# Gated recurrence in 64-wide blocks, GpSimd's products on VectorE, and head norm weights applied at the transposed copies

**Profiler page.** The page is one execution under the profiler, slowest core; times in us unless marked ns, Lnnn a source line. Parts: engine busy times, 40 slices in busy tenths (PEclk is TensorE's granted clock), DMA queues, the critical chain, the costliest instruction groups (busy, mean ns, idle before and its releaser), DMA issues.

```text
span 2885.2 us, 40050 instructions
## 1 busy us (share of the span) xinstructions
PE 2706.9 (94%) x16152; PEld 1978.2 (69%) x16152; DVE 1523.7 (53%) x1940; ACT 921.5 (32%) x1035; POOL 254.8 (9%) x294
## 2 busy tenths in 40 slices
PE   8999999999899999998899999999975899999998
PEld 8896444444775444444887888878864788898787
DVE  7876111111773111111777656676599665577755
ACT  4533111110541111110544443454331354353442
POOL 2000000000000000000020000226055000012000
PEclk9999999999999999999999999999987899999999
DMA  9305999999739999999833555355530355542550
GB/s 323 114 1 196 420 421 422 422 422 418 249 115 370 421 422 422 422 422 411 258 100 121 189 189 154 117 178 188 179 98 1 132 177 188 160 146 74 190 190 15
DMA packets 261834, 681.92 MB, mean 236 GB/s; under 512 B 10984, under 2 KB 183280, under 8 KB 211008
## 3 DMA queue, kind: packets, MB, share of 16 engines
q1 hardware_dynamic: 255520, 652.37, 60.5%
q0 software_dynamic: 6176, 27.60, 2.8%
HBM read 678.88 MB, written 1.05 MB: 236 GB/s over the span
## 4 chain that ended last, share of the span: by engine, by line
PE 68%; DVE 15%; SPq 10%; DMA 4%; issue 2%; ACT 2%; DVEq 0%; ACTq 0%
PE psum L649 11%; PE psum L1844 10%; SPq L1794 9%; PE psum L665 7%; PE psum L392 7%; PE psum L376 6%; PE psum L650 6%; PE psum L1869 4%; DMA ring<-moe_w 4%; PE psum L1827 3%; PE psum L315 3%; DVE ring_r L344 2%; PE psum L2449 2%; PE psum L1880 1%; DVE scratch L937 1%
## 5 line engine op out<-in xcount | busy, mean ns | idle before, releaser
L649 PE MATMUL psum<-scratch_r,scratch_r 128*128 128x512 f32 x1408 | 498.3, 398 | 0.1
L650 PE MATMUL psum<-scratch_r,ring_r 128*128 128x256 f32 x1408 | 395.0, 281 | 0.0
L1844 PE MATMUL psum<-ring,scratch 128*64 128x512 f32 x1424 | 317.1, 594 | 14.1 <-DMA ring<-moe_w 13.9
L649 PEld LDWEIGHTS psum<-scratch_r,scratch_r 128*128 128x128 f32 x1408 | 264.4, 188 | 67.5 <-DVE scratch_r L492 2.8
L705 DVE TENSOR_TENSOR ring_r<-ring,scratch_r 128x2048 fp32r<-128x2048 f32 x132 | 295.9, 2294 | 21.9 <-ACT scratch_r L698 21.6
L2043 DVE SCALAR_TENSOR_TENSOR hT_r<-psum,small,hT_r 128x512 fp32r<-128x512 f32 x66 | 46.5, 747 | 453.1 <-ACT hT_r L1982 453.1
L650 PEld LDWEIGHTS psum<-scratch_r,ring_r 128*128 128x128 f32 x1408 | 265.8, 189 | 1.4
L698 ACT CAST scratch_r<-ring 128x2048 fp32r<-128x2048 f32 x132 | 246.9, 1913 | 57.8 <-PE psum L665 57.7
L1844 PEld LDWEIGHTS psum<-ring,scratch 128*64 128x64 f32 x1424 | 101.8, 137 | 209.0 <-issue 206.3
L344 DVE TENSOR_TENSOR ring_r<-ring,scratch_r 128x2048 fp32r<-128x2048 f32 x88 | 208.2, 2375 | 64.5 <-ACT scratch_r L339 62.7
L665 PE MATMUL psum<-scratch_r 128*128 128x512 f32 x704 | 218.9, 392 | 2.4 <-DVE scratch_r L747 2.4
(11 more groups left out here) (544 smaller groups left out, 4156.7 us busy)
## 6 DMA issues: line engine op xcount, KB each, us to landing
ring<-moe_w SPq DMA_DIRECT2D x264, 1024.0 KB, 25.3
scratch<-moe_w SPq DMA_DIRECT2D x120, 1024.0 KB, 25.6
ring<-ffn_w_gate_up SPq DMA_DIRECT2D x88, 1024.0 KB, 5.1
ring<-ffn_w_down SPq DMA_DIRECT2D x44, 1024.0 KB, 4.9
ring<-hgrn_w_in SPq DMA_DIRECT2D x32, 1024.0 KB, 5.7
ring<-a_w_in SPq DMA_DIRECT2D x16, 1024.0 KB, 13.1
ring<-mlstm_w_in SPq DMA_DIRECT2D x12, 1024.0 KB, 5.3
ring<-kv_w SPq DMA_DIRECT2D x8, 1024.0 KB, 12.2
```

The source lines that it names most:

```text
L649: pe.matmul(bank, w[0][:, j, fc], both[:, :, j, :], start=(j == 0), stop=False)
L650: mm = pe.matmul(bank[:, 0:T], w[1][:, j, fc], both[:, 0, j, :], start=False, stop=(j == KT - 1))
L1844: mm = pe.matmul(psum[c, k, :], xg[:, j, c], ws[x][:, i, k, :], start=(j == 0), stop=(j == KT - 1))
```

**Old kernel.**

| | value |
|---|---|
| time, median of 3 runs | 2887.25 us (2885.67 to 2889.5) |
| the profiled execution's own time | 2886.76 us |
| its span in the profile | 2885.2 us |
| TensorE matmul busy (PE) | 2706.9 us, 94% |
| TensorE weight load busy (PEld) | 1978.2 us, 69% |
| VectorE busy (DVE) | 1523.7 us, 53% |
| ScalarE busy (ACT) | 921.5 us, 32% |
| GpSimd busy (POOL) | 254.8 us, 9% |
| mean granted TensorE clock | 0.973 of full |

**Computes.**

```python
def _hgrn2_mixer(x, w_in, norm_w, w_out, lb):
    ...
    q, f, v, g = jnp.split(x @ w_in, 4, axis=-1)
    ...
    k = (1.0 - lb) * jax.nn.sigmoid(-f)
    q = jax.nn.silu(q.astype(jnp.float32))
    ...
    def step(s_prev, inp):
        qb, kb, vb, lfb = inp
        b = jnp.cumsum(lfb, axis=2)
        diff = b[:, :, :, None, :] - b[:, :, None, :, :]
        decay = jnp.exp(jnp.where(mask[:, :, None], diff, -jnp.inf))
        att = jnp.einsum('bhtd,bhsd,bhtsd->bhts', qb, kb, decay)
        o = jnp.einsum('bhts,bhse->bhte', att, vb) + jnp.einsum('bhtd,bhde->bhte', qb * jnp.exp(b), s_prev)
        ...
    o = _head_rmsnorm(_from_chunks(oc), norm_w.astype(jnp.float32))
    o = o.reshape(bsz, seq, D_MODEL) * jax.nn.silu(g.astype(jnp.float32))
    return o.astype(x.dtype) @ w_out
```

**Modification.** In the gated recurrence the diagonal product and the levels 1 to 32 no longer multiply whole 128x128 tiles: each tile gives its two 64x64 diagonal blocks, one written to PSUM partitions 0 to 63 and one to 64 to 127, so that a level fills two PSUM banks instead of four and VectorE copies half as many columns. Level 64 gives its one off-diagonal block. The x10 product moves ahead of level 64. GpSimd's products by q become VectorE's. The gate is multiplied in when the sum over v leaves PSUM, and the square for the norm is taken from PSUM. In all mixers with a head norm the weight becomes a per-partition scale of the copies that empty the transposes; "dn" and "ml" multiply their gate ahead of the norm's scale, and GpSimd no longer multiplies weight into gate.

```diff
-        dn_norm_w = sb("dn_norm_w", [P, HD])
-        da_norm_w = sb("da_norm_w", [P, HD])
-        hg_norm_w = sb("hg_norm_w", [P, 2, HD])
+        norm_w = sb("norm_w", [P, 4])
+        NORM_W = {"dn": 0, "da": 1, "hg0": 2, "hg1": 3}
...
+        def head_gate_dve(dve, o, t, gate):
+
+            x = tile_of(o, t)
+            dve.tensor_tensor(x, x, tile_of(gate, t), ALU.mult).then_inc(dve_step, 1)
+            dve.wait_ge(dve_step, dve_steps.next())
+
+        def head_scale_dve(dve, key, o, t, scale=1.0):
 
             v, st, hs, nth = dve, st_h, slice(t * H, (t + 1) * H), HEAD_NORM[key] - TT + t + 1
             dve.wait_ge(sem("head_rms"), nth)
@@ -967,12 +972,7 @@
                 v.tensor_scalar(st[:, 2, hs], st[:, 2, hs], scale, None, ALU.mult).then_inc(dve_step, 1)
                 dve.wait_ge(dve_step, dve_steps.next())
             x = tile_of(o, t)
-            v.tensor_tensor(heads(x), heads(x), bc(st[:, 2, hs], [P, H, HD]), ALU.mult).then_inc(dve_step, 1)
-            dve.wait_ge(dve_step, dve_steps.next())
-            if gate is not None:
-                v.tensor_tensor(x, x, tile_of(gate, t), ALU.mult).then_inc(sem("head_normed"), 1)
-            else:
-                v.tensor_tensor(heads(x), heads(x), w.unsqueeze(1).broadcast_to([P, H, HD]), ALU.mult).then_inc(sem("head_normed"), 1)
+            v.tensor_tensor(heads(x), heads(x), bc(st[:, 2, hs], [P, H, HD]), ALU.mult).then_inc(sem("head_normed"), 1)
             dve.wait_ge(sem("head_normed"), nth)
...
-        def weigh_gate(pool, gate, w):
-
-            pool.tensor_tensor(gate.rearrange("p (a n) -> p a n", n=HD), gate.rearrange("p (a n) -> p a n", n=HD),
-                               w.unsqueeze(1).broadcast_to([P, 2 * H, HD]), ALU.mult).then_inc(sem("gate_weighted"), 1)
+        def norm_weight(key):
+            return norm_w[:, NORM_W[key]:NORM_W[key] + 1]
...
+                hi, x = o_parts(key, t)[0][:, 4 * q:4 * q + 4, :], bank_of(key, "oT", 2 * t + q).rearrange("p (c n) -> p c n", c=4)
+                if key in NORM_W:
+                    act.activation(hi, x, ACT.Copy, scale=norm_weight(key)).then_inc(sem("o_high"), 1)
+                else:
+                    act.copy(hi, x).then_inc(sem("o_high"), 1)
...
+                x = bank_of(key, "oT", 2 * t + q).rearrange("p (c n) -> p c n", c=4)
+                if key in NORM_W:
+                    dve.scalar_tensor_tensor(out=lo, in0=x, scalar=norm_weight(key), in1=hi, op0=ALU.mult, op1=ALU.subtract)\
+                        .then_inc(sem("o_low"), 1)
+                else:
+                    dve.tensor_tensor(lo, x, hi, ALU.subtract).then_inc(sem("o_low"), 1)
...
+            dve.wait_ge(sem("dn_z"), 1)
+            head_gate_dve(dve, o_dn, 0, zs)
+            head_scale_dve(dve, "dn", o_dn, 0)
...
-            weigh_gate(pool, zs, dn_norm_w[:, :])
...
-            head_scale_dve(dve, "da", da_o, 0, None, da_norm_w[:, :], scale=1.0 - LAM_INIT)
+            head_scale_dve(dve, "da", da_o, 0, scale=1.0 - LAM_INIT)
...
+        HG_SIDE = P // 2
+        HG_IN_SIDE = N_LV - 1
+        HG_ORDER = [*range(HG_IN_SIDE), N_LV, N_LV - 1]
+        side_ident = small[:, 384:384 + HG_SIDE]
+        side_level = small[:, 448:448 + HG_IN_SIDE * HG_SIDE // 2].bitcast(BF16).rearrange("p (n c) -> p n c", n=HG_IN_SIDE)
+        upper, lower = slice(0, HG_SIDE), slice(HG_SIDE, P)
+        hg_sides = m16(hg_AT)[:, :, upper]
+
+        def in_sides(x):
+            return x.rearrange("p (m n) -> p m n", n=HG_SIDE)
...
+            t += ahead[:1] + tiles_of("d", 2, "dve") + ahead[1:]
+            for i, n in enumerate(HG_ORDER):
+                t += [("lv", 2 * n + b, "dve") for b in range(2)] if n < N_LV else tiles_of("x10", 2, "act")
+                t += [(name, u, "act") for name, u in HG_BETWEEN[i:i + 1]]
...
-            for g in range(4):
-                pe.wait_ge(*bank_free(key, "d", g))
-                bank = bank_of(key, "d", g)
-                for c in range(4):
-                    m = 4 * g + c
-                    mm = e.matmul(bank[:, c * P:(c + 1) * P], k16[:, m, :], q16[:, m, :], start=True, stop=True)
+            def products(bank, x, y, b, pairs):
+
+                for c in range(H):
+                    for rows_, cols_ in pairs:
+                        mm = e.matmul(in_sides(bank)[rows_, c, :], x[:, H * b + c, rows_], y[:, H * b + c, cols_], start=True, stop=True)
                 mm.then_inc(psum_ready, 1)
+
+            for b in range(2):
+                pe.wait_ge(*bank_free(key, "d", b))
+                products(bank_of(key, "d", b), k16, q16, b, ((upper, upper), (lower, lower)))
             for unit in HG_AHEAD[1:]:
                 project(*unit)
-            for n in range(N_LV + 1):
-                pe.wait_ge(sem("hg_wq"), (N_LV + 1) * o + n + 1)
-                pe.wait_ge(sem("hg_wk"), (N_LV + 1) * o + n + 1)
+            for i, n in enumerate(HG_ORDER):
+                pe.wait_ge(sem("hg_wq"), (N_LV + 1) * o + i + 1)
+                pe.wait_ge(sem("hg_wk"), (N_LV + 1) * o + i + 1)
                 if n < N_LV:
-                    W16 = m16(hg_W[n % 2])
-                    for g in range(4):
-                        pe.wait_ge(*bank_free(key, "lv", 4 * n + g))
-                        bank = bank_of(key, "lv", 4 * n + g)
-                        for c in range(4):
-                            m = 4 * g + c
-                            mm = e.matmul(bank[:, c * P:(c + 1) * P], W16[:, m, :], W16[:, m, :], start=True, stop=True)
-                        mm.then_inc(psum_ready, 1)
-                    for unit in HG_BETWEEN[n:n + 1]:
-                        project(*unit)
+                    W16 = m16(hg_W[i % 2])
+                    for b in range(2):
+                        pe.wait_ge(*bank_free(key, "lv", 2 * n + b))
+                        products(bank_of(key, "lv", 2 * n + b), W16, W16, b,
+                                 ((upper, upper), (lower, lower)) if n < HG_IN_SIDE else ((upper, lower),))
                 else:
-                    W8 = heads(hg_W[n % 2])
+                    W8 = heads(hg_W[i % 2])
...
+                for unit in HG_BETWEEN[i:i + 1]:
+                    project(*unit)
...
+            mixer_end_pe(pe, key, hg_o, 2, HG_LN[o] + 1, apart=True)
...
-                head_square_act(act, hg_o, hg_tmp, t, taken(key, "o", 2 * t + 1))
+                act.wait_ge(*taken(key, "o", 2 * t + 1))
+                bank = jobs.banks[jobs.of[key, "o", 2 * t]]
+                a.activation(tile_of(hg_tmp, t), psum[:, bank:bank + 2, :].rearrange("p b n -> p (b n)"), ACT.Square).then_inc(sem("head_square"), 1)
...
-        def hg_pool(pool, o):
-
-            g = pool
-            for n in range(N_LV + 1):
-                pool.wait_ge(sem("hg_exp"), (N_LV + 1) * o + n + 1)
-                if n == 0:
-                    pool.wait_ge(*taken(f"hg{o}", "q", 3))
-                m = 1 << n
-                w, q = (x.rearrange("p (b f r) -> p b f r", f=2, r=m)[:, :, 1, :] for x in (hg_W[n % 2], hg_q))
-                g.tensor_tensor(w, w, q, ALU.mult).then_inc(sem("hg_wq"), 1)
-                pool.wait_ge(sem("hg_wq"), done("hg_wq"))
-                if n == 4:
-                    pool.wait_ge(*taken(f"hg{o}", "g", 3))
-                    weigh_gate(pool, hg_g, hg_norm_w[:, o, :])
...
+            for s in (upper, lower):
+                v.tensor_copy(side_level[s, :, :], level[s, 0:HG_IN_SIDE, s]).then_inc(dve_step, 1)
+                dve.wait_ge(dve_step, dve_steps.next())
...
-            def k_part(n):
-
-                m = 1 << n
-                dve.wait_ge(sem("hg_exp"), (N_LV + 1) * o + n + 1)
-                w, k = (x.rearrange("p (b f r) -> p b f r", f=2, r=m)[:, :, 0, :] for x in (hg_W[n % 2], hg_k))
+            def parts(i):
+
+                m = 1 << HG_ORDER[i]
+                dve.wait_ge(sem("hg_exp"), (N_LV + 1) * o + i + 1)
+                w, k = (x.rearrange("p (b f r) -> p b f r", f=2, r=m)[:, :, 0, :] for x in (hg_W[i % 2], hg_k))
                 v.tensor_tensor(w, w, k, ALU.mult).then_inc(sem("hg_wk"), 1)
                 dve.wait_ge(sem("hg_wk"), done("hg_wk"))
+                w, q = (x.rearrange("p (b f r) -> p b f r", f=2, r=m)[:, :, 1, :] for x in (hg_W[i % 2], hg_q))
+                v.tensor_tensor(w, w, q, ALU.mult).then_inc(sem("hg_wq"), 1)
+                dve.wait_ge(sem("hg_wq"), done("hg_wq"))
 
             A16 = m16(hg_AT)
             dve.wait_ge(psum_ready, job(key, "q", 3))
             exponents(0)
-            for g in range(4):
-                dve.wait_ge(psum_ready, job(key, "d", g))
-                bank = bank_of(key, "d", g)
-                v.tensor_tensor(A16[:, 4 * g:4 * g + 4, :], bank.rearrange("p (c n) -> p c n", c=4),
-                                          ident[:, :].unsqueeze(1).broadcast_to([P, 4, P]), ALU.mult).then_inc(dve_took, 1)
+            for b in range(2):
+                dve.wait_ge(psum_ready, job(key, "d", b))
```

(123 more changed lines are left out.)

6 lines of the change are left out of this document (removed).

**Outcome.** The edit saved 0.87% of the run time.

The changed kernel takes 2863.76 us (median of 4 runs, 2859.17 to 2864.38) against 2888.38 us for the kernel before (4 runs, 2885.67 to 2889.54): ratio 0.9913, 95% interval 0.9895 to 0.993. That is 24.6 us less; 2860 us was forecast, with 2845 to 2876 us as the range. The profiled execution after is the fastest of its four, 2859.17 us, with a span of 2857.6 us, so the two traces differ by 27.6 us, some 3 us more than the medians.

A forecast was written before the change was run, and what follows sets the result against it. TensorE was taken to bound the gated recurrence; cheaper products, gaps and the gate, less end and set-up losses, gave about 12.5 us in each of two recurrences, plus about 2.5 us in three other mixers: 2860 us, range 2845 to 2876.

The forecast's parts named there:

- The price of a level: Gated recurrence: a level's 64-wide products fall from 3.81 us to about 2.2 us, between 1.9 and 2.7.
- TensorE bounds the levels: Gated recurrence: TensorE still bounds after the change; VectorE needs about 6.5 us of a cycle of about 9 us.
- the sum of 13 us: Each recurrence, diagonal product and six levels: 11 us saved by cheaper products and about 2 us by the gaps.
- the gaps: Waits of TensorE at some levels, such as 1.66 us, about 3 us in one recurrence; about 2 us saved.
- VectorE with GpSimd's products: Strongest opposing case: small matmuls do not overlap, VectorE bounds, a level takes 13 us instead of 11; 2911 us; slower 0.06.
- the move of GpSimd's products buys little by itself: Gated recurrence levels: GpSimd's product by q (2.88 us) is over before the projection unit ends, so moving it gains little.
- The end of the recurrence: Each recurrence's end gives back 1 us, as x10 and level 64 wait one after the other for VectorE's products.
- The head norms: Gate's 1.22 us ahead of the recurrence's transposes goes away; the other three mixers together gain about 2.5 us.
- the three other mixers: Head norms outside the recurrences: a multiply lost or hidden behind the root ahead of the transposes, about 2.5 us together.
- tails: Ends of the two recurrences, where x10 and level 64 wait for VectorE: 1 us given back in each.
- set-up loss: Set-up copies in each gated recurrence, forecast to cost about 0.5 us.

**Why the prediction was right, and where it was off.**

**Main cause.** The kernel is faster because the level products of the gated recurrence are written as pairs of 64-wide matmuls into the two column halves of the array, in turn, and the two of a pair run at once: in the trace the records of a level start in pairs, 7 ns apart. A level fell from 3.81 (or 3.73) to 2.08 us of TensorE's time, and TensorE was the engine that set the pace. With full 128x128 tiles put back and all else kept as changed, the kernel took 2879.33 us, a ratio of 0.9975 to the kernel before instead of 0.9913: about 18 of the 25 us. With the 64-wide products kept and only their order changed, so that neighbours no longer alternate between the halves, a level took 3.41 us and the kernel 2876.62 us, a ratio of 0.9964. From one level to the next it was then 10.44 us, hardly less than the 10.48 us with full tiles, against 9.12 us with alternation. So what makes a level cheap is the alternation; half-size matmuls by themselves are worth next to nothing, since there are twice as many.

The other parts of the change, each taken back alone or made alone, were worth about 7 us (the products by q back on GpSimd: 2870.92 us) and 7.5 us (the new head norms alone in the kernel before: 2879.64 us). These shares add to more than 25 us, since what one part is worth depends on the others.

**The price of a level, forecast 2.2 us, was right (2.08 us).** It was taken from the experts' matmuls of 64 stationary columns, at 0.22 us a record against 0.46 us at 128 columns. The Trainium skill, page "TensorEngine Tiling (Array Packing)", section "Key Properties", says that different tiles of the array can load weights and multiply in parallel, and its section "Theoretical Speedup" gives up to 2x for a dimension of 64. The traces agree: 3.73/2.08 = 1.8.

**That TensorE bounds the levels, before and after, was right, and the sum of 13 us for it came out by two errors that cancel.** The diagonal product and six levels with their projection units were to save 11 us in each recurrence by the cheaper products and 2 us by the gaps; 13.3 and 14.0 us were measured. The kernel with full tiles put back, which has no gaps, tells the two apart: it needs 73.4 us for this stretch, the kernel before 77.0 and 77.7 us, the kernel after 63.7 us. So the products gave 9.6 us, and the gaps 3.7 and 4.4 us, of which 1.6 us in the second recurrence is a level at the lower clock. The products gave less than 7 x 1.6 us because the projection unit behind a 64-wide level takes 0.2 us longer up to the next level (7.11 against 6.91 us). VectorE with GpSimd's products did not become the bound: the levels follow at 9.12 us with no wait of TensorE between.

**That the move of GpSimd's products buys little by itself was right for full tiles only, and there by a balance that the forecast did not see.** The two kernels with full tiles, with and without the move, took 2879.33 and 2879.64 us: the move closed a gap of 2.5 us in each recurrence and cost as much at its end. With 64-wide products, putting them back on GpSimd cost about 7 us (2870.92 us). None of it was in the levels: TensorE waited 4.77 us for the last product and then ran level 64 and the first half of the sum over v at 1.2 GHz.

**The end of the recurrence was mis-sized.** The forecast took 1 us given back in each, because x10 and level 64 wait one after the other for VectorE. It was 3.0 and 1.7 us. TensorE waits 2.16 and 2.15 us ahead of level 64, and, which the forecast left out, 0.89 us more ahead of the sum over v, since the copy of level 64 now comes last. Level 64 itself became cheaper, from 3.73 to 2.08 us, which the forecast left out as well. It could have been cheaper still: it has one block per tile, so its 32 records all go to the same column half, nothing runs beside them, and they take as long as the 64 of another level. In the first recurrence the granted clock was 0.54 there, after 2.16 us of idle TensorE, and they took 3.48 us.

**The head norms were mis-sized, with errors that cancel.** The forecast had 1.2 us for each recurrence and 2.5 us for the three other mixers. Each recurrence gained 2.6 us. By the two timelines the multiply ahead of the first transposes is 1.2 us of it, but not by its absence alone. In the kernel before TensorE's residual product ended at the same moment as that multiply, at 1535.73 us against 1535.61 us:

```profile
1532.13 3.60 PE L464 MATMUL psum<-h,dn_gate_w 128*128 128x512 f32 x8
```

The change also puts half of this product, that of the second token tile, behind the first transposes (apart=True in the diff). By these two ends the transposes could hardly have started earlier without it; no run takes the two apart, and the forecast did not name this step. The rest comes with VectorE reaching the low parts of the output weights earlier, for which TensorE had waited 1.78 us and then run at the lower clock (granted 0.51 from 1550.2 to 1553.6 us), while the moved half fills the time ahead of the second transposes.

The three other mixers gained nothing. In "da" the transposes came right behind TensorE's own filler matmuls. In the kernel before, the timeline ahead of the transposes (L1003) of "da" reads:

```profile
842.22 2.74 PE L433 MATMUL psum<-ident 128*128 128x512 f32 x6
...
843.76 1.23 DVE L975 TENSOR_TENSOR scratch<-scratch,da_norm_w 128x1024 f32<-128x1024 f32 x1
...
845.04 1.10 PE L1003 MATMUL psum<-ident,scratch 128*128 128x128 f32 x8
```

TensorE ends its filler at 844.96 and VectorE its multiply at 844.99: two ends at once, and taking one away moves next to nothing. The first transposes of "dn" came right behind TensorE's own residual product, with VectorE's multiply done 1.6 us earlier. In "ml" the first transposes did wait 1.48 us for VectorE, and wait 0.19 us after, but the stretch behind them grew from 24.5 to 25.8 us. The rows show where: the gate's multiply for the second token tile now stands ahead of VectorE's work on the output weights, and TensorE waits for these, first in the kernel before, then in the kernel after.

```profile
1881.23 1.19 PE L315 MATMUL psum<-ring_r,scratch_r 128*128 128x512 f32 x4 [0.46 <-DVE ring_r L344]
```

```profile
1868.26 1.20 PE L314 MATMUL psum<-ring_r,scratch_r 128*128 128x512 f32 x4 [1.74 <-DVE ring_r L343]
```

That wait is 1.73 or 1.74 us in all five kernels with the new norms. The same order in "dn" brought a wait of 1.32 us for the output weights where the second transposes had waited 0.91 us, and "dn" lost some 0.5 us. What the whole stage of "ml" gained lies between 1.8 us and a loss of 0.6 us over the five kernels; the rest of that spread stays open.

**The sum.** Levels and gaps carried 27.3 us where 26 were forecast, tails gave back 4.7 where 2 were, and the norms of the recurrences gave 5.2 where 2.4 were. The other mixers and everything else gave about nothing, where 2.5 us of gain and 1 us of set-up loss were forecast. The set-up copies, 0.9 us of VectorE in each recurrence, cost nothing that shows. That is 27.6 us for the profiled execution and 24.6 us between the medians, against 27 us (from 2887.25 to 2860) forecast. The mechanism was the forecast one; that the total came out so near is in part luck, since most of its terms were off and the errors went both ways.

**What to carry to other kernels.**

Where only diagonal blocks of a product are wanted, splitting it into two halves of 64 stationary columns pays if neighbours in the queue go to different column halves, and hardly otherwise: look at how an existing group with 64 columns runs, records by busy time, before costing it. A last level with one block per tile has no neighbour to run beside, and costs as much as one with two (2.08 us). Count a saving from one start to the next, not by the busy time of the piece alone: here the level fell by 1.65 us and the distance between levels by 1.36 us. Before counting a multiply that leaves VectorE's chain, look whether TensorE's own queue ends at the same moment or later: at the first transposes of "dn" and "da" it did, and the multiply was free; in the recurrence it did too, and the gain came only with the split of TensorE's product. And a multiply that is moved forward delays what now stands behind it, as "ml" shows (1.3 us won ahead of the first transposes, 1.3 us lost behind them).

**What the runs showed of the hardware that was not expected.**

- 64-wide float32 records that alternate between the two column halves of the array start in pairs, 7 ns apart, one pair every 58 ns; those that go to the same half start one by one, every 58 ns; 128-wide ones start every 112 ns. A projection unit behind a 64-wide level takes 7.11 us up to the next level, with alternation or without, against 6.91 us behind a level of full tiles.
- Short waits of TensorE were followed by the 1.2 GHz level in some places and not in others. In the kernel after, a wait of 2.16 us was followed by it in the first recurrence (granted clock 0.54 over the stretch, 32 records in 3.48 us), and one of 2.15 us in the second was not (granted 1.00, that is 2.4 GHz, the same 32 records in 2.08 us). In the kernel before, a wait of 1.66 us was not (a level in 3.81 us at 1.00), and one of 1.95 us was (a level in 5.44 us at 0.68). With GpSimd's products back, a wait of 4.77 us brought level 64 and the first half of the sum over v down to 1.2 GHz (granted 0.50; 3.67 and 3.76 us). A short idle time in a dense stretch can thus cost about its own length again, and not every time; what decides it, no run here shows.
- VectorE's operations on SBUF were up to four times as long beside a GpSimd operation (a copy 0.69 us to 2.73 us, a subtraction 1.23 us to 4.50 us). The Trainium skill, page "SBUF — State Buffer", section "Who interferes with whom", has the port pair that VectorE and GpSimd share as an exclusive lock; its section "Summary: rules for kernel authors" says that with two SBUF inputs on VectorE and a GpSimd operation that reads SBUF, the second to issue blocks until the first finishes. The traces agree: VectorE's 4.50 us began 1.10 us after GpSimd's 4.51 us and ended 1.09 us after them, a little less than the subtraction takes alone.
- The same happens the other way round. In the kernel with GpSimd's products put back, GpSimd's were longer too: 3.44 us in the mean against 2.67 us in the kernel before. At the end of a recurrence VectorE began its product 0.04 us ahead (1506.95 against 1506.99 us) and kept its 1.23 us, while GpSimd's took 3.40 us, 1.07 us more than the shortest in the kernel before (2.33 us).
